# Retention keys turned by DMA transposes, the key decay moved to the values, and a merge buffer laid out by chunk

### Which function is being tuned?

```python
k = rotary(k, positions) * (dk ** -0.5)
intra_decay = jnp.where(dist >= 0, jnp.exp(log_g[:, None, None] * jnp.maximum(dist, 0.0)), 0.0)
q_decay = jnp.exp(log_g[:, None] * (idx + 1.0))[:, :, None]
k_decay = jnp.exp(log_g[:, None] * (C - 1.0 - idx))[:, :, None]
chunk_decay = jnp.exp(log_g * C)[:, None, None]
def step(state, qkv):
    qc, kc, vc = qkv
    scores = jnp.einsum('bhid,bhjd->bhij', qc, kc) * intra_decay
    out = (jnp.einsum('bhij,bhje->bhie', scores, vc)
           + jnp.einsum('bhid,bhde->bhie', qc * q_decay, state))
    state = chunk_decay * state + jnp.einsum('bhjd,bhje->bhde', kc * k_decay, vc)
    return state, out
...
ret = rms_norm(ret) * jax.nn.silu(rg)
y = gt[:, :, 0] * (ret @ w_br_ret) + gt[:, :, 1] * (dif @ w_br_diff) + gt[:, :, 2] * (mo @ w_br_mem)
```

### Which lines change?

The eight TensorE transposes of a unit and the four VectorE write-backs are replaced by two DMA transposes from `kr` to `kT`, which leave the keys without a decay. The decay goes into the values, as a scale per partition in ScalarE's eviction, with a column of `pvec` for each head and chunk. The score mask is then the same 0/1 triangle for all heads, and a factor per chunk is applied with it: four VectorE instructions of 128 columns in place of one of 512. `RT` holds each chunk's four blocks side by side, with a dependency of its own for every chunk, and the merge reads 512 positions as four runs of 128 columns.

```diff
-            RT, RTb = L.one("RT", NT * 16 * TT, BF16, NT * 4)
+            RT, RTb = L.one("RT", NT * 16 * TT, BF16, NT * 16)
...
         def r_vev(b, pp, c, key):
-            yield act(vR[pp][:, c * TT:(c + 1) * TT], bk(b), AF.Copy, [bkb[b]], [vRb[pp][c]], TT)
+            w = PV_VDEC + key[1] * 4 + c
+            yield act(vR[pp][:, c * TT:(c + 1) * TT], bk(b), AF.Copy, [bkb[b], b_const], [vRb[pp][c]], TT,
+                      scale=pvec[:, w:w + 1])
...
-        def r_kt(u, h, t, pp):
-            for c2 in range(2):
-                yield r_tp.free
-                b = r_tp.get()
-                pb = bk(b).bitcast(BF16)
-                for i4 in range(4):
-                    c, dc = c2 * 2 + i4 // 2, i4 % 2
-                    yield tp(pb[:, i4 * 128:(i4 + 1) * 128], kr[pp][:, dc * TT + c * 128:dc * TT + (c + 1) * 128],
-                             [krb[pp]], [bkb[b]], i4 == 3)
-                for cc in range(2):
-                    c = c2 * 2 + cc
-                    n = t * 4 + c
-                    yield ts(kT[pp][:, c * 256:(c + 1) * 256], pb[:, cc * 256:(cc + 1) * 256],
-                             pvec[:, PV_KDEC + h:PV_KDEC + h + 1], float(GAMMA[h] ** (-128.0 * (n - 7))), ALU.mult, ALU.mult,
-                             [bkb[b], b_const], [kTb[pp]], 256)
-                r_tp.put(b)
+        def r_kt(pp):
+            for dc in range(2):
+                sl = slice(dc * TT, (dc + 1) * TT)
+                yield flip(kT[pp][:, sl].rearrange("p (c d) -> p c d", c=4), kr[pp][:, sl], [krb[pp]], [kTb[pp][dc]], 131072)
...
-            o3 = RT[:, (t * 16 + h * 4) * TT:(t * 16 + h * 4 + 4) * TT].rearrange("p (a b) -> p a b", a=4)
-            yield flip(o3[:, :, c * 128:(c + 1) * 128], rets[i][:, :], [retsb[i]], [RTb[t * 4 + h]], 131072)
+            o = (t * 16 + h * 4 + c) * TT
+            yield flip(RT[:, o:o + TT].rearrange("p (e q) -> p e q", e=4), rets[i][:, :], [retsb[i]],
+                       [RTb[t * 16 + h * 4 + c]], 131072)
...
-                    dec = cret[:, h * 128:(h + 1) * 128].rearrange("p (o q) -> p o q", o=1).broadcast_to([128, 4, 128])
-                    yield tt(sD[pp][:, :].rearrange("p (c q) -> p c q", c=4), bk(b).rearrange("p (c q) -> p c q", c=4), dec,
-                             ALU.mult, [bkb[b], b_cret], [sDb[pp]], TT)
+                    for c in range(4):
+                        sl = slice(c * 128, (c + 1) * 128)
+                        yield stt(sD[pp][:, sl], bk(b)[:, sl], float(GAMMA[h] ** (128.0 * (t * 4 + c - 8))), keep[:, :],
+                                  ALU.mult, ALU.mult, [bkb[b], b_keep], [sDb[pp]], 190)
...
-                                yield mm(bk(st[dc]), kT[pp][:, c * 256 + dc * 128:c * 256 + (dc + 1) * 128],
-                                         vR[pp][:, c * TT:(c + 1) * TT], n == 0, True, [kTb[pp], vRb[pp][c]],
+                                yield mm(bk(st[dc]), kT[pp][:, dc * TT + c * 128:dc * TT + (c + 1) * 128],
+                                         vR[pp][:, c * TT:(c + 1) * TT], n == 0, True, [kTb[pp][dc], vRb[pp][c]],
...
+        def r_src(t, k):
+            o = t * 16 + k // 4 * 4
+            r5 = RT[:, o * TT:(o + 4) * TT].rearrange("p (c e q) -> p c e q", c=4, e=4)
+            return r5[:, :, k % 4, :], RTb[o:o + 4]
...
-            yield from merge("mr", lambda t, k: (RT[:, (t * 16 + k) * TT:(t * 16 + k + 1) * TT], RTb[t * 4 + k // 4]), 16, 4, 0,
+            yield from merge("mr", r_src, 16, 4, 0,
```

More of the change, by code:

```diff
@@ L36 @@
 PV_GDQ, PV_GDK, PV_GMQ, PV_GMK, PV_INV = 32, 33, 34, 36, 38
-PV_KDEC, PV_F2, PV_LNF = 40, 44, 48
+PV_F2, PV_LNF, PV_VDEC = 40, 44, 64
 CB_ID, CB_O1024, CB_BD64, CB_O256, CB_ONE, CB_TRI, CB_N = 0, 128, 256, 384, 512, 640, 768
@@ L391, in build_program @@
         wo_d = din("w_o", [2, 128, 4096])
-        pvec_d = din("pvec", [128, 64])
+        pvec_d = din("pvec", [128, 128])
         lamv_d = din("lamv", [1, 384])
-        cret_d = din("cret", [128, 512])
+        keep_d = din("keep", [128, 128])
         cbf_d = din("cbf", [128, CB_N], BF16)
@@ L447, in many @@
                 return [b[0] for b in both], [b[1] for b in both]
-        pvec = fixed("pvec_sb", 64, F32)
+        pvec = fixed("pvec_sb", 128, F32)
         cbf = fixed("cbf_sb", CB_N, BF16)
-        cret = fixed("cret_sb", 512, F32)
+        keep = fixed("keep_sb", 128, F32)
         gdo = fixed("gdo_sb", 1, F32)
@@ L469, in build_program @@
         b_eps = Buf("eps")
-        b_cret = Buf("cret")
+        b_keep = Buf("keep")
         b_lam = Buf("lam")
@@ L515, in build_program @@
             for i in range(2):
-                for lst, bl, nm, n, dt in ((qr, qrb, "qr", 1024, BF16), (kr, krb, "kr", 1024, BF16),
-                                           (kT, kTb, "kT", 1024, BF16), (sgt, sgtb, "sgt", 512, F32)):
-                    t_, b_ = L.one(f"{nm}{i}", n, dt)
+                for lst, bl, nm, n, dt, parts in ((qr, qrb, "qr", 1024, BF16, 1), (kr, krb, "kr", 1024, BF16, 1),
+                                                  (kT, kTb, "kT", 1024, BF16, 2), (sgt, sgtb, "sgt", 512, F32, 1)):
+                    t_, b_ = L.one(f"{nm}{i}", n, dt, parts)
                     lst.append(t_)
@@ L857, in load_consts @@
             flags.add(("f1", "x0"))
-            yield spdma(cret[:, :], cret_d[:, :], [], [b_cret], 262144)
+            yield spdma(keep[:, :], keep_d[:, :], [], [b_keep], 65536)
             yield spdma(lamv[:, :], lamv_d[0:1, :].broadcast_to([128, 384]), [], [lamvb], 200000)
@@ L1032, in r_core @@
                         st = [st_pool.get(), st_pool.get()]
-                    yield from r_kt(u, h, t, pp)
+                    yield from r_kt(pp)
                     yield flag(("rr", u, 0))
@@ L1124, in merge @@
                             ap, b_ = src(t, k)
-                            yield mm(bk(z), wt[:, o:o + 128], ap, k == 0, k == nk - 1, [wb, b_], [bkb[z]], TT)
+                            b_ = b_ if isinstance(b_, list) else [b_]
+                            yield mm(bk(z), wt[:, o:o + 128], ap, k == 0, k == nk - 1, [wb] + b_, [bkb[z]], TT)
                         sch.spawn(ev(z, g, t, c), 1)
@@ L1600, in _consts @@
 def _consts():
-    cret = np.zeros((128, 512), dtype=np.float32)
     idx = np.arange(128, dtype=np.float64)
[L1603 to L1606, removed]
+    keep = (idx[None, :] >= idx[:, None]).astype(np.float32)
     cbf = np.zeros((128, CB_N), dtype=np.float32)
@@ L1614, in _consts @@
     cbf[:, CB_TRI:CB_TRI + 128] = np.where(idx[None, :] >= idx[:, None], 0.0, -1.0e6)
-    return cret, cbf.astype(ml_dtypes.bfloat16)
+    return keep, cbf.astype(ml_dtypes.bfloat16)
 def _pvec(inp):
-    pv = np.zeros((128, 64), dtype=np.float32)
+    pv = np.zeros((128, 128), dtype=np.float32)
     def fm(v):
@@ L1635, in _pvec @@
         g = GAMMA[h]
-        pv[:, PV_KDEC + h] = (g ** (127.0 - idx) / 16.0).astype(np.float32)
+        for n in range(16):
+            pv[:, PV_VDEC + h * 16 + n] = (g ** (127.0 - idx - 128.0 * (n - 7)) / 16.0).astype(np.float32)
         pv[:, PV_F2 + h] = (g ** (2.0 * (idx + 1.0)) / 512.0).astype(np.float32)
@@ L1660, in make_in_maps @@
 def make_in_maps(inp, ncores=NCORES):
-    cret, cbf = _consts()
+    keep, cbf = _consts()
     ffn_cols = [np.concatenate([_span(b * 256, 256), _span(DFF + b * 256, 256)]) for b in range(11)]
@@ L1676, in make_in_maps @@
         "w_o": _blocks(inp["w_o"][0], half),
-        "cret": cret,
+        "keep": keep,
         "pvec": _pvec(inp),
```

### What does the profiler show before the change?

One profiled execution on the slowest core, in us unless ns is written; L12 is line 12 of the kernel. 1 busy time (PEld: TensorE's weight loads), 2 busy tenths in 40 slices (PEclk: granted clock), 3 DMA queues, 4 the chain that ended last, 5 costly groups with the idle time before them and its releaser, 6 DMA issues.

```text
span 2415.1 us, 34622 instructions; the slowest of 8 cores (2411.1 to 2415.1 us)
## 1 busy us (share of the span) xinstructions
PE 2345.1 (97%) x13568; PEld 1131.1 (47%) x13568; DVE 1248.6 (52%) x2411; ACT 962.3 (40%) x1647; POOL 140.7 (6%) x173
## 2 busy tenths in 40 slices
PE   6999999999999999999999999999999999999998
PEld 2444444444444444454444465565554444444443
DVE  5577334485555562112444576777754655344334
ACT  3111110247766764134631487788861121101110
POOL 1000000110000000000000111111100110000000
PEclk9999999999999999999999999999999999999999
DMA  8231321342332414242012200200205322211203
GB/s 233 39 58 24 52 41 30 100 110 37 63 56 39 73 25 79 49 74 53 18 18 44 45 2 2 48 7 2 36 2 139 70 44 35 53 35 19 52 18 139
DMA packets 52109, 124.56 MB, mean 52 GB/s; under 512 B 36976, under 2 KB 37232, under 8 KB 40688
## 3 DMA queue, kind: packets, MB, share of 16 engines
q0 software_dynamic: 10512, 75.50, 18.2%
q1 hardware_dynamic: 41440, 46.84, 6.7%
HBM read 172.66 MB, written 16.78 MB: 78 GB/s over the span
## 4 chain that ended last, share of the span: by engine, by line
PE 91%; ACT 3%; DVE 3%; DMA 1%; issue 1%; SPq 0%; DVEq 0%; ACTq 0%; POOLq 0%
PE pw L597 91%; ACT ET L608 2%; DMA wbuf<-w_in 1%; PE pw L601 1%; ACT nrs L608 1%; DMA xT<-x 0%; DVE dU L612 0%; DVE qraw L631 0%; DVE drc L612 0%; DVE dn L612 0%; DVE dU L631 0%; ACT L608 0%; DVE hT L612 0%; DVE mqn L612 0%; ACT nsq L608 0%
## 5 line engine op out<-in xcount | busy, mean ns | idle before, releaser
L597 PE MATMUL pw<-hT,wbuf 128*128 128x512 bf16 x4864 | 1170.3, 381 | 13.2 <-DVE hT L612 4.4
L597 PEld LDWEIGHTS pw<-hT,wbuf 128*128 128x128 bf16 x4864 | 470.9, 98 | 549.0 <-issue 30.0
L608 ACT ACTIVATE sgf<-pw 128x512 f32<-128x512 f32 x176 | 104.2, 596 | 703.7 <-PE pw L597 703.7
L597 PE MATMUL pw<-uu,wbuf 128*128 128x512 bf16 x1408 | 334.4, 379 | 0.0
L597 PE MATMUL pw<-wbuf,hT 128*128 128x512 bf16 x1280 | 305.7, 379 | 1.1 <-DMA wbuf<-w_in 1.1
L608 ACT ACTIVATE ET<-pw 128x1024 bf16<-128x1024 f32 (+1 forms) x288 | 265.8, 973 | 64.3 <-PE pw L597 62.7
L620 DVE TENSOR_TENSOR uu<-pw,sgf 128x512 bf16<-128x512 f32 x176 | 120.9, 690 | 277.6 <-PE pw L597 277.3
L597 PEld LDWEIGHTS pw<-uu,wbuf 128*128 128x128 bf16 x1408 | 137.8, 98 | 165.9
L597 PEld LDWEIGHTS pw<-wbuf,hT 128*128 128x128 bf16 x1280 | 122.6, 98 | 136.0 <-issue 3.6
L597 PE MATMUL pw<-Vd,ET 128*128 128x129 bf16 x2176 | 174.1, 220 | 7.4 <-ACT ET L608 4.2
L612 DVE SCALAR_TENSOR_TENSOR xT<-pw,xT 128x512 f32<-128x512 f32 x192 | 130.7, 689 | 75.7 <-PE pw L597 71.9
(11 more groups left out here) (125 smaller groups left out, 2197.6 us busy)
## 6 DMA issues: line engine op xcount, KB each, us to landing
wbuf<-w_in POOLq DMA_DIRECT2D x26, 1024.0 KB, 10.6
wbuf<-w_ffn_in POOLq DMA_DIRECT2D x21, 1024.0 KB, 10.1
wbuf<-w_ffn_out POOLq DMA_DIRECT2D x10, 1024.0 KB, 9.5
xs<-xT SPq DMA_DIRECT2D x4, 2048.0 KB, 14.2
xT<-x SPq DMA_DIRECT2D x6, 1024.0 KB, 23.5
wbuf<-w_br_ret POOLq DMA_DIRECT2D x4, 1024.0 KB, 10.0
wbuf<-w_mem_kv POOLq DMA_DIRECT2D x4, 1024.0 KB, 11.1
x2l<-xs SPq DMA_DIRECT2D x2, 2048.0 KB, 15.1
```

The costliest lines, as they stand in the source:

```text
L597: return Op("pe", lambda e: e.matmul(out, lhsT=lhsT, rhs=rhs, start=start, stop=stop, **kw), reads, writes, n / 2400.0 + 0.003, 0.17, sign ...
L608: return Op("act", lambda e: e.activation(out=out, in_=in_, func=func, **kw), reads, writes, c, 0.08, fuse=("accum_out" not in kw), tab=TA ...
```

### How long did it take before?

| | |
|---|---|
| time, median of 3 runs (lowest to highest) | 2416.55 us (2415.44 to 2417.32) |
| the profiled execution: its time, its span | 2416.2 us, 2415.1 us |
| spans of the 8 cores | 2411.1 to 2415.1 us |
| TensorE matmul busy | 2345.1 us, 97% of the span |
| VectorE busy, ScalarE busy | 1248.6 us (52%), 962.3 us (40%) |
| chain that ended last, by engine | PE 91%, ACT 3%, DVE 3%, DMA 1% |
| DMA packets; those under 512 B | 52109; 36976 |

### What was expected?

The prediction took TensorE to bound the retention: 2416.55 us, less 7.0 for key transposes leaving its stream, plus 1 for late DMA transposes, made 2410.5 us, range 2404 to 2420 us.

### Faster or slower?

Run time stayed within half a per cent, down by 0.32%.

| | before | after |
|---|---|---|
| time, median of the executions | 2416.86 us | 2408.86 us |
| lowest to highest | 2415.44 to 2417.82 us | 2407.97 to 2409.78 us |
| ratio after to before (95% interval) | | 0.9968 (0.9957 to 0.9978) |
| spans of the 8 cores in the profiled execution | 2411.1 to 2415.1 us | 2402.5 to 2407.7 us |

The changed kernel is faster by 0.32%, which is 7.7 us by the ratio and 8.0 us by the medians. Executions in which some cores show a lower granted clock (0.81 to 0.98 in place of 0.995) occur with every kernel here but one and are left out of all times, among them four at about 2450 us of the changed kernel with its key transposes put back on TensorE, with which that kernel's ratio to the kernel before would be 1.0085 (1.0051 to 1.0119).

A forecast was written before the change was run, and what follows sets the result against it.

The forecast's parts named there:

- TensorE bounds the retention: Retention: TensorE busy 109.43 of 110 us; 32 groups of four key transposes at 0.22 us leave its stream, 7.0 us.
- The DMA transposes of the keys are hidden: Retention: a unit's two DMA transposes land within 4 us, inside the 9.1 us from rotated keys to first use.
- VectorE and ScalarE have room: Retention: VectorE 61.07 and ScalarE 76.78 of 110 us busy, so masks, scale and write-backs count nothing.
- The merge reads four runs of 128 columns as fast as one of 512: Merge: reading the same 512 columns in four runs was counted as free.
- The strongest way to a slower kernel: Changes of heads: key transposes meet weight loads, TensorE stands 7.5 us at two, 2424.6 us; chance of slower 0.11.
- the price that was set: Changes of heads: worst landing 16.6 us less 9.1 us until first use, 7.5 us of TensorE standing each.
- the term for late key transposes: Where a head's weights are loaded: late landings of key transposes, worst 16.6 us, add 1 us.

### Why was the prediction right?

The main cause of the measured 7.7 us is that 128 transposes of the keys, eight for each of 16 units, left TensorE's stream: with the same 128 transposes added to the changed kernel as unread work, the retention took 7.1 us longer than in the changed kernel, and the kernel stood at 0.9995 of the time before, against 0.9968 without them.

- *TensorE bounds the retention, and its transposes cost it 0.22 us for a group of four, 7.0 us in all.* Right. In the trace of before a transpose's row shows 219 ns, but rows of neighbouring matmuls overlap; start to start it is 55 ns. The kernel with the added transposes shows eight of them as 0.45 us of an unbroken chain, 7.2 us in all. The Trainium skill, page "TensorE: Matmul & The Clock Gate", Part 2, gives 55.6 ns from one matmul of 128 columns to the next; this trace agrees, with 56 ns.
- *The DMA transposes of the keys are hidden, but for 1 us of late ones.* The mechanism was right; the term was mis-sized and is 0: no wait of TensorE for them is seen on any core. They land after 2.5 us in the median, and the first use comes 7.8 us after the keys in the unit shown. The slowest, 13.9 us, belongs to the first unit, whose keys are first used some 36 us later.
- *VectorE and ScalarE have room, so the masks, the scale and the write-backs count nothing.* Right for the changed kernel as a whole, but wrong as a rule about engines with room. With the decay moved alone, the kernel was 0.30% slower than before; with the merge buffer by chunk alone, 0.22% slower. In both, VectorE stood idle on every core behind a write to `rets`, the pair of buffers that holds a finished chunk until its DMA transpose (the output transpose) has landed, and TensorE ran dry behind VectorE. The prediction gives no reason why the whole change should escape this stall; that it does is luck.
- *The merge reads four runs of 128 columns as fast as one of 512.* Right: 179.5 us against 179.8 for the merge with this buffer alone. What was not foreseen is that the new order of instructions gives back some of the gain there: in two traces of the changed kernel the merge is 1.5 and 2.2 us longer than before, and TensorE waits in it for ScalarE. With the old buffer put back into the changed kernel it was 0.3 us longer, and with the transposes added again, at the new buffer, 0.1; the times of the changed kernel with either buffer (0.9968 and 0.9961 of before) do not separate them.
- *The strongest way to a slower kernel: key transposes collide with weight loads at the changes of heads.* The collision is real, and the price that was set, a landing of 16.6 us less 9.1 us of room, was wrong for the keys: at the changes of heads their transposes landed after 4.5 to 9.4 us on the slowest core, and the first use came 13.65 us after the first was issued. The collision costs through the output transposes: with the decay moved alone, one took 14.63 us to land where two weight loads were issued 0.2 and 1.9 us after it, on a core where TensorE then waited 6.4 us. In the kernel before and in the changed one output transposes land late too (15.0 and 9.5 us at the same place), but VectorE needs their buffers only later, and in the changed kernel it waits 0.5 us at most. The Trainium skill, page "DMA: Bandwidth & Descriptors", section "Issuing engines are not separate DMA queues", says that DMAs started by different engines run on the same 16 DMA engines and interleave. The runs agree: weight loads from GpSimd's queue stretched a transpose of SyncE's queue from 2.4 to 14.63 us.

So the predicted gain of 6.0 us (7.0 less 1) was 1.7 us short of 7.7, the term for late key transposes being 1 us of it; the interval of the measured ratio, which is 5.3 to 10.4 us, holds both. From the first gate product of the retention to the last merge matmul the change gained 7.6 us, of which the transposes added again took back 6.3. The 9.8 us between the retention's own marks is more than that in part because some eight matmuls come after the last mark in the changed kernel. What stays open is the rest: 1 to 2 us beside the transposes, among them about 1 us in the attention. They come with a new order of instructions on every engine, and no run separated them. Nor was it tried whether the changed kernel would escape the stall in another order of its instructions.

### What carries over to other kernels?

Price a matmul that leaves a full TensorE by the starts of its neighbours, not by the duration of its row. Look for every buffer that waits for a DMA and stands in an engine's order ahead of something that TensorE needs: with two buffers, one transpose that meets a weight load stops an engine that is half idle, if its buffer is the one needed next. And do not add up parts: here the decay alone and the buffer alone each cost 5 to 7 us, and the whole gained 7.7.

### What did the runs show of the hardware?

A DMA transpose of 128 x 512 bf16 lands after 2.4 us in the median. The same instruction took 14.63 us when two loads of 1 MB started 0.2 and 1.9 us after it, 15.0 us when it was issued between two such loads, and still 9.5 us when it was issued 5.9 us after the first of them. So a landing was late in all three kernels compared at this place, and whether it cost anything hung on whether VectorE needed its buffer before it had landed.

TensorE's granted clock makes one program's stretch differ between cores: from the last gate product to the first merge matmul the changed kernel took 3.7 us on cores at 1.00 (2.4 GHz) and 5.2 us on cores at a mean of 0.67, between 2.4 and 1.2 GHz. On cores of both kinds TensorE waited 1.5 us for a gate product at the start of that stretch.
